# Two token tiles in work at once: norms beside the other tile's matmuls, attention by key blocks inside the other tile's down projection

### Which function is being tuned?

```python
def reference(x, ...):
    x = x + 0.5 * swiglu_ffn(rmsnorm(x, ffn1_norm), w_gate1, w_up1, w_down1)     # d_ff 2816
    x = x + hybrid_mixer(rmsnorm(x, mix_norm), w_in, ..., w_out)
    x = x + 0.5 * swiglu_ffn(rmsnorm(x, ffn2_norm), w_gate2, w_up2, w_down2)
    return rmsnorm(x, final_norm)

def swiglu_ffn(x, w_gate, w_up, w_down):
    return (jax.nn.silu(x @ w_gate) * (x @ w_up)) @ w_down

def hybrid_mixer(h, w_in, q_gain, k_gain, rel_bias, pool_w, pool_scale, w_out):
    proj = h @ w_in                                  # 1024 -> q, k, v, u, 512 each
    a = chunked_attention(q, k, v, q_gain, k_gain, rel_bias)
    p = multiscale_pool(u, pool_w, pool_scale)       # trailing means of 2/4/8/16 frames
    return jnp.concatenate([a, p], axis=-1) @ w_out
```

### What was edited?

The work of two tiles is interleaved. From the third tile on, a round is: gate and up of tile c (with the transposes of tile c-1's third norm between its matmuls), its down projection, gate and up of FFN2 of tile c-1 (with the second norm of tile c), input projection of tile c (with the first norm of tile c+1), down projection of tile c-1 with tile c's attention woven in, output projection of tile c. x has three buffers and the normalized, transposed input two; the result is written over x. Attention goes by key block and pair of heads: a unit has 512 columns for each of two heads, its scores go to two banks, one exponential covers both heads; the bias is multiplied on only for near blocks (it is constant for the far ones). Values come out transposed, 64 rows for each head, and a matmul with ones, of the same width, gives the sums; this removes the transposes and copies after attention. Every sixth down matmul (or thirteenth between pairs of heads) is followed by the scores of one unit and the values of the unit two before. Roots become exp(-0.5 ln). The constants load after the first tile of x. The matmuls of the projections stay as many and as wide.

```diff
-SPAIR = ((0, 1), (2, 3), (6, 7))
...
+UNITS = (
+    (NEAR, ((3, 0, 1), (-1, 1, 1), (0, 0, 2))),
+    (FAR, ((-4, 4, 1), (-2, 2, 3))),
+    (NEAR, ((1, 0, 2), (2, 0, 2))),
+    (FAR, ((-3, 3, 2), (0, 2, 2))),
+    (FAR, ((-1, 2, 3), (1, 2, 1))),
+)
+NPAIR = 4
+NPT = 4
+MIX_ORDER = (4, 5, 6, 7, 0, 1, 2, 3)
...
+    stages = [("gu", 0, 0), ("dn", 0, 0), ("gu", 1, 0), ("pr", 0, 0), ("dn", 1, 0), ("wo", 0, 0), ("pr", 1, 0),
+              ("gu", 0, 1), ("dn", 0, 1), ("wo", 1, 0)]
+    for c in range(2, NT):
+        stages += [("gu", c, 0), ("dn", c, 0), ("gu", c - 1, 1), ("pr", c, 0), ("dn", c - 1, 1), ("wo", c, 0)]
+    stages += [("gu", NT - 1, 1), ("dn", NT - 1, 1)]
...
-        xres2 = sb("xres", [128, 2, NS, D], F32)
-        junk = sb("junk", [128, D], BF16)
+        xres = sb("xres", [128, 3, NS, D], F32)
         st = sb("st", [128, 48], F32)
         xn = sb("xn", [128, 2, D], BF16)
-        hT = sb("hT", [128, NDC, T], BF16)
+        hT = sb("hT", [128, 2, NDC, T], BF16)
...
+        def weave(c):
+            out, at, n = {}, 8, len(units_of(c))
+            for k in range(n + 2):
+                out[at] = k
+                p = last_of_pair(c, k - 2)
+                at += 13 if 0 <= p < NPAIR - 1 else 6
+            return out
...
+            def norm_rows(i, n, of, before):
+                for ts in range(NS):
+                    e.wait_ge(of, before + ts + 1)
+                    squares(i, n, ts)
+                    root(n, ts, 1)
...
+                    if kind == NEAR:
+                        m = near_index(c, n)
+                        if m >= 2:
+                            e.wait_ge(v_pt, near_done(m - 2))
+                        e.activation(out=expS[:, m % 2, :, 0:w], in_=scores, func=AF.Exp, scale=0.125).then_inc(a_exp, 1)
+                    else:
+                        if U >= NPT:
+                            e.wait_ge(p_pv, U - NPT + 1)
+                        e.activation(out=PT[:, U % NPT, :, 0:w], in_=scores, func=AF.Exp, scale=0.125).then_inc(a_exp, 1)
...
+                def inverse(p):
+                    P = NPAIR * c + p
+                    e.wait_ge(p_pv, unit0(c) + (p + 1) * per)
+                    if p >= 2:
+                        e.wait_ge(v_att, P - 1)
+                    else:
+                        e.wait_ge(v_qk, 8 * c + 8)
+                    e.activation(out=rr[:, p % 2, :], in_=bank[3], func=AF.Ln).then_inc(a_lnd, 1)
+                    e.wait_ge(a_lnd, P + 1)
+                    e.activation(out=rr[:, p % 2, :], in_=rr[:, p % 2, :], func=AF.Exp, scale=-1.0).then_inc(a_rec, 1)
...
-            for i in range(NT):
-                ffn(i, 0)
-                for ts in range(NS):
-                    e.wait_ge(v_xf, (4 * i + 1) * 4 + ts + 1)
-                    std(4 + ts, xres2[:, i % 2, ts, :])
-                mixer(i)
-                for ts in range(NS):
-                    e.wait_ge(v_xw, (2 * i + 1) * 4 + ts + 1)
-                    std(8 + ts, xres2[:, i % 2, ts, :])
-                ffn(i, 1)
-                if i + 1 < NT:
-                    for ts in range(NS):
-                        norm1_piece(i + 1, ts)
...
+            for c in range(2, NT):
+                gate(c, 0, NT, 0, 0)
+                norm_rows(c, 1, v_xf, rows_of_down(c, 0) + 4)
+                gate(c - 1, 1, c + 1, 12, NFC - 1)
+                project(c)
+                attend(c)
+                final_batch(c - 1)
+                norm_rows(c, 2, v_xw, 8 * c + 4)
...
+            def gate_up(i, f, trans, j0, free, count):
+                F = ffns.index((i, f))
+                u0 = unit_at["gu", i, f]
+                h = hT[:, i % 2]
+                e.wait_ge(v_hT, piece(i, 2 * f, 3) + 1)
                 for j in range(NFC):
                     n = F * NFC + j
                     lo = (j % 2) * 128
                     gu, uu = u0 + 2 * (j // 2), u0 + 2 * (j // 2) + 1
                     gw, uw = slot(gu, 256), slot(uu, 256)
+                    if trans is not None and j0 <= j < j0 + NS:
+                        if j == j0 and count > 0:
+                            e.wait_ge(free, count)
+                        transposed(*trans, j - j0)
...
+                def scores(n):
+                    p, kind, pieces = todo[n]
+                    U = unit0(c) + n
+                    if n == 0:
+                        e.wait_ge(v_hid, F * NFC + NFC)
+                        e.wait_ge(v_qk, 8 * c + 8)
+                        e.wait_ge(a_v, 4 * c + 4)
+                    else:
+                        e.wait_ge(a_exp, U)
+                    for kb, d0, nd, at in columns_of(pieces)[0]:
+                        sl = (4 * c + kb) % 8
+                        for hh in range(2):
+                            pr = hh * 64
+                            ins = e.matmul(bank[hh][:, at * 128:(at + nd) * 128],
+                                           lhsT=kT[pr:pr + 64, p, sl * 128:(sl + 1) * 128],
+                                           rhs=qn[pr:pr + 64, p, (kb + d0) * 128:(kb + d0 + nd) * 128], start=True, stop=True)
+                    ins.then_inc(p_S, 1)
...
+                    placed = columns_of(pieces)[0]
+                    for m_, (kb, d0, nd, at) in enumerate(placed):
+                        sl = (4 * c + kb) % 8
+                        to = slice((kb + d0) * 128, (kb + d0 + nd) * 128)
+                        begin, end = first and m_ == 0, last and m_ == len(placed) - 1
+                        for hh in range(2):
+                            h = 2 * p + hh
+                            ins = e.matmul(bank[2][hh * 64:hh * 64 + 64, to], lhsT=V[:, sl, h * 64:h * 64 + 64],
+                                           rhs=PT[:, U % NPT, hh, at * 128:(at + nd) * 128], start=begin, stop=end,
+                                           skip_group_check=True)
+                        for hh in range(2):
+                            ins = e.matmul(bank[3][hh * 64:hh * 64 + 64, to], lhsT=ones[:],
+                                           rhs=PT[:, U % NPT, hh, at * 128:(at + nd) * 128], start=begin, stop=end,
+                                           skip_group_check=True)
+                    ins.then_inc(p_pv, 1)
...
+                def woven(m):
+                    if m in steps:
+                        k = steps[m]
+                        if k < len(todo):
+                            scores(k)
+                        if k >= 2:
+                            values(k - 2)
...
+                            for fl in range(4):
+                                fc = 4 * k + fl
+                                ins = e.matmul(bank[4 + ts], lhsT=hid[:, fc, ts * 128:(ts + 1) * 128], rhs=w[:, fl, :],
+                                               start=(fc == 0), stop=False)
+                                if ts == NS - 1 and fl == 3:
+                                    ins.then_inc(p_wd, 1)
+                                m += 1
+                                woven(m)
...
-            norm(0, 0)
-            for i in range(NT):
-                ffn(i, 0, nothing)
-                norm(i, 1)
-                mixer(i)
-                norm(i, 2)
-                if i + 1 < NT:
-                    def next_norm(k):
-                        if k == 0:
-                            e.wait_ge(v_xf, (2 * i + 1) * 8 + 4)
-                        transposed(i + 1, 0, k)
-                    ffn(i, 1, next_norm)
-                else:
-                    ffn(i, 1, nothing)
...
+            for c in range(2, NT):
+                e.wait_ge(v_xw, 8 * (c - 1) + 4)
+                gate_up(c, 0, (c - 1, 2), 3, v_xw, 8 * c)
+                e.wait_ge(v_xw, 8 * c)
+                e.wait_ge(v_hT, piece(c - 1, 2, 3) + 1)
+                down(c, 0, -1)
+                gate_up(c - 1, 1, (c, 1), 3, v_xf, rows_of_down(c, 0) + 8)
+                e.wait_ge(v_hid, (ffns.index((c - 1, 1)) + 1) * NFC)
+                project(c, (c + 1, 0) if c + 1 < NT else None)
+                e.wait_ge(a_ln, 8 * c + 8)
+                e.wait_ge(a_pool, 4 * c + 4)
+                down(c - 1, 1, c)
+                mix(c, None)
```

More of the change, by code:

```diff
@@ L24 @@
 UTILE = 2 * UFF + UMIX
-SPAIR = ((0, 1), (2, 3), (6, 7))
+NEAR, FAR = "near", "far"
+UNITS_FIRST = (
+    (NEAR, ((0, 0, 2), (1, 0, 2))),
+    (FAR, ((0, 2, 2), (1, 2, 1))),
+    (NEAR, ((2, 0, 2), (3, 0, 1))),
+)
[5 more added lines that the diff above has]
+    (FAR, ((-1, 2, 3), (1, 2, 1))),
+)
+NPAIR = 4
+NPT = 4
+MIX_ORDER = (4, 5, 6, 7, 0, 1, 2, 3)
 def build_program(S):
@@ L152, in released @@
         def released(u):
[L154 to L178, removed]
+            kind, i, f, k = units[u]
+            if kind == "gu":
+                return (p_gate if k % 2 == 0 else p_up), ffns.index((i, f)) * NFC + 2 * (k // 2) + 2
@@ new lines, in released, with piece, rows_of_down, units_of @@
+            return (p_wo0, 2 * i + half + 1) if blk == 0 else (p_wo, (2 * i + half) * 4 + 4)
+        def piece(i, n, ts):
```

(294 more changed lines are left out.)

507 lines of the change are left out of this document (237 added, 270 removed).

### What did one profiled run look like?

One profiled execution on the slowest core, in us unless ns is written; L12 is line 12 of the kernel. 1 busy time (PEld: TensorE's weight loads), 2 busy tenths in 40 slices (PEclk: granted clock), 3 DMA queues, 4 the chain that ended last, 5 costly groups with the idle time before them and its releaser, 6 DMA issues.

```text
span 2828.4 us, 38771 instructions; the slowest of 8 cores (2823.3 to 2828.4 us)
## 1 busy us (share of the span) xinstructions
PE 2578.8 (91%) x13632; PEld 1260.1 (45%) x13632; DVE 960.4 (34%) x1476; ACT 897.9 (32%) x1674; POOL 339.1 (12%) x646
## 2 busy tenths in 40 slices
PE   3988999889998899988999989988899989998898
PEld 1444444444444444454444544445444454444543
DVE  1144231542315413163232532326222353223522
ACT  2143231532306323162231621316213162142521
POOL 1110111001110011100111011110111101111010
PEclk9996999879998799977999789997899969999699
DMA  9982999629995399954999459993599936998276
GB/s 190 150 124 48 147 162 185 110 48 149 168 179 98 60 148 171 177 86 74 147 182 168 71 90 148 185 158 61 102 149 187 151 53 115 146 177 136 46 124 115
DMA packets 102041, 366.62 MB, mean 130 GB/s; under 512 B 11232, under 2 KB 11488, under 8 KB 101728
## 3 DMA queue, kind: packets, MB, share of 16 engines
q0 software_dynamic: 92448, 327.39, 72.7%
q1 hardware_dynamic: 9408, 36.75, 3.9%
HBM read 674.68 MB, written 16.78 MB: 244 GB/s over the span
## 4 chain that ended last, share of the span: by engine, by line
PE 74%; DVE 8%; issue 7%; ACT 5%; DMA 5%; DVEq 0%; ACTq 0%; SPq 0%; POOLq 0%
PE ps L575 20%; PE ps L579 20%; PE ps L591 11%; PE ps L607 8%; DMA wr<-w 4%; PE ps L617 3%; PE ps L754 3%; PE ps L703 2%; PE ps L767 2%; PE ps L549 2%; DVE PT L477 2%; PE ps L637 1%; DVE xn L382 1%; PE ps L718 1%; DMA xres<-x 1%
## 5 line engine op out<-in xcount | busy, mean ns | idle before, releaser
L575 PE MATMUL ps<-hT,wr 128*128 128x512 bf16 x2816 | 679.9, 385 | 28.8 <-DVE hT L388 16.1
L579 PE MATMUL ps<-hT,wr 128*128 128x512 bf16 x2816 | 671.8, 382 | 0.0
L218 POOL DMA_DIRECT2D wr<-w x640 | 337.7, 529 | 2453.9 <-PE ps L575 975.5
L417 DVE TENSOR_TENSOR hid<-sg,ps 128x512 bf16<-128x512 f32 x352 | 242.0, 688 | 950.5 <-PE ps L579 896.4
L257 ACT ACTIVATE sg<-ps 128x512 f32<-128x512 f32 x352 | 210.2, 597 | 835.7 <-PE ps L575 835.2
L575 PEld LDWEIGHTS ps<-hT,wr 128*128 128x128 bf16 x2816 | 276.8, 99 | 372.8 <-issue 52.3
L579 PEld LDWEIGHTS ps<-hT,wr 128*128 128x128 bf16 x2816 | 277.6, 99 | 339.7 <-issue 13.4
L591 PE MATMUL ps<-wr,hid 128*128 128x512 bf16 x1408 | 306.5, 379 | 0.0
L237 ACT ACTIVATE junk<-xres 128x1024 bf16<-128x1024 f32 x128 | 133.7, 1045 | 433.4 <-DVE xres L428 323.7
L477 DVE TENSOR_TENSOR PT<-expS,etab 128x640 bf16<-128x640 f32 (+4 forms) x256 | 193.7, 780 | 114.7 <-ACT expS L310 112.9
L607 PE MATMUL ps<-wr,hid 128*128 128x512 bf16 x1024 | 227.1, 379 | 0.0
(11 more groups left out here) (60 smaller groups left out, 1580.2 us busy)
## 6 DMA issues: line engine op xcount, KB each, us to landing
wr<-w POOLq DMA_DIRECT2D x608, 512.0 KB, 8.8
xres<-x SPq DMA_DIRECT2D x8, 2048.0 KB, 29.4
y<-ostage SPq DMA_DIRECT2D x32, 512.0 KB, 10.0
wr<-w POOLq DMA_DIRECT2D x32, 256.0 KB, 8.8
etab<-biasT SPq DMA_DIRECT2D x1, 2560.0 KB, 15.8
gfin_s<-gfin SPq DMA_DIRECT2D x1, 512.0 KB, 5.2
poolw_s<-poolw POOLq DMA_DIRECT2D x1, 128.0 KB, 13.5
cb_s<-cb POOLq DMA_DIRECT2D x1, 64.0 KB, 6.1
```

Of the source, the lines that this page charges most:

```text
L218: e.dma_start(out=wr[:, u % NW, 0:width(u)], in_=w_h[u % UTILE, :, 0:width(u)]).then_inc(s_w[u % NW], 16)
L417: e.tensor_tensor(out=hid[:, j, :], in0=sg[:, j % 2, :], in1=bank[2 + j % 2], op=ALU.mult).then_inc(v_hid, 1)
L575: ins = e.matmul(bank[j % 2], lhsT=gw[:, c, lo:lo + 128], rhs=hT[:, c, :], start=(c == 0), stop=(c == NDC - 1))
L579: ins = e.matmul(bank[2 + j % 2], lhsT=uw[:, c, lo:lo + 128], rhs=hT[:, c, :], start=(c == 0), stop=(c == NDC - 1))
```

### How fast was the old version?

| | |
|---|---|
| time, median of 3 runs | 2828.25 us (2827.4 to 2830.5) |
| profiled execution: its own time | 2829.98 us |
| its span on the slowest core | 2828.4 us (all cores: 2823.3 to 2828.4) |
| TensorE busy, mean granted clock | 2578.8 us (91%), 0.909 |
| VectorE, ScalarE, GpSimd busy | 960.4, 897.9, 339.1 us |
| weight queue, share of the 16 DMA engines | 72.7% |
| chain that ended last | TensorE 74%, VectorE 8%, issue 7%, ScalarE 5%, DMA 5% |

### Faster or slower?

The kernel now needs 11.6% less time.

The changed kernel takes 2501.73 us (median; 2500.68 to 2504.51), the one before 2828.85 us in the same runs: a ratio of 0.8845, 95% interval 0.883 to 0.886, or 327 us less. The forecast was 2520 us, within 2440 to 2605.

What follows compares the result with a forecast made beforehand. TensorE was taken to bound the kernel. Saving 33 to 46 us per tile, times 8, gives 265 to 370; start and end about cancel; 2828 - 305 = 2523, so 2520 us was predicted, 8 in 10 within 2440 to 2605.

Steps and rivals of the forecast that it cites:

- The feed-forward matmuls: FFN1 and FFN2: the change leaves their 1056 matmuls per tile, 228 us, alone.
- weights to keep up: Feed-forward stages: weights arrive in time although the DMA share stands at 1.06, so TensorE never rests.
- The stretch between FFN1 and FFN2: From FFN1's end to FFN2's first matmul: 112 us per tile becomes about 81, or 68 with overlapping head pairs.
- the slow first matmuls: Start of FFN2: its first 8 matmuls take 3.57 us against 1.73; removing this gives 2 us more per tile.
- the 33 to 46 forecast: Whole tile: 33 to 46 us saved, all on TensorE's path; times 8, 265 to 370 us.
- Attention's matmuls: Attention, 61,440 columns per tile: 26 us if head pairs run one after the other, 13 if their array halves overlap.
- the 7 allowed for waits: Projections and weave: 7 us per tile allowed for waits within the shortened stretch between FFN1 and FFN2.
- The strongest way to be slower: Woven stage at clock 0.50: its 38 + 26 us double, total about 3040 us; chance of slower 0.04.
- Start and end: Kernel's ends: the exposed last norm costs about 10 us back; the earlier start gains about as much.
- The last tile's third norm: End of the kernel: this norm stays exposed, about 10 us back.

### Why was the prediction right?

The main cause of the 327 us is the order of the work. Undoing the weave alone (a tile's attention ahead of the other tile's down projection, not between its matmuls) gave back 185 us, putting 13 norms back outside the other tile's matmuls 106 us, and both together about 285 us (by four cores of one die): seven eighths of the gain. The new form of attention is worth nothing without the weave: alone it took 43.1 us per tile, the old one 40.5.

Point by point:

- The feed-forward matmuls were said to stay as they are, 228 us per tile, and weights to keep up. Right: a plain down projection takes 38.1 us after, as its 176 matmuls did at full rate before, and no wait of TensorE for a weight is among the larger ones in the steady rounds, although the queue now takes 79.4% of the engines' span.
- The stretch between FFN1 and FFN2, 112 us per tile, was to become 81 us, or 68 if the two heads of a pair overlap on the array. It became 76 us (the 304.3 us of a round less 228). With the slow first matmuls and other seams gone a tile saves 41.1 us, within the 33 to 46 forecast.
- Attention's matmuls were put at 26 us one after the other, or at 13 overlapped, with the first the likelier. This is the one mis-sized term of a tile: they cost 20 us (a down projection takes 58.1 us with attention woven in, 38.1 without), and overlap is the rule. With both heads of a pair on the same half of the array, in all scores and in the values of 88 of 152 units, the kernel took 2572 us, 70 us more than with a half for each; the added columns cost 71 at 0.2156 us per 512. What the 13 us lacked is another thing: a unit's columns take 0.65 us overlapped, but a woven unit lengthens the stage by 1.0, so some 7 us per tile go where one kind of matmul follows another. In the trace of a unit, about 0.1 us without columns lies at each of its three changes: from down matmuls to scores, from scores to values, and back. The Trainium skill, TensorEngine Tiling (Array Packing), Key Properties, states that changing the tiling mode drains the engine. These gaps agree with that, but no run here took the changes away, so the 7 us are put down to them by the trace alone. That the forecast came within 18 us of the time is thus partly luck: it lay between two values for attention, the first thought likelier, and the second held, with these 7 us on top of the 7 allowed for waits.
- The same section of the Trainium skill states that tiles operate independently. The 70 us agree with it. A run in which a unit's scores, and then its values and sums, were issued for one head ahead of the other, only 9 us slower, adds that heads need not alternate for it.
- 7 us were allowed for waits in the projections and the weave. About that is there, half of it elsewhere: 3.4 us at the start of FFN2's gate and up, where ScalarE finishes four rows of a norm before the first silu, and about 3.7 in the input projection (35.7 us, with 140 matmuls of 0.2156 us and 1.8 us of transposes).
- The strongest way to be slower, the woven stage at clock 0.50, did not come about: the clock there is 1.00. The clock was the smaller part of what the weave is worth in any case: with attention outside it, a unit came every 1.72 us while the granted clock was still 1.00 and every 1.93 us once it was 0.50, against 1.0 us woven in. The larger part is the passing of scores to the exponential and back, which other matmuls now fill.
- Start and end were said to cancel, and they do: eight times 41.1 us is 329, and 327 were measured. The first down projection begins at 112.9 us in place of 126.7, about 14 us gained, with one norm of the next tile already done by then. The last tile's third norm stays exposed as forecast, 9.6 us from its output projection's last matmul (2367.5) to FFN2's first (2377.1). The output projection gained 1.55 us per tile (15.35 to 13.8), since it no longer begins at a low clock. The earlier start, the output projection and the norms that were not put back may be much of the 42 us that the two undone parts leave; none of them was tried by itself.

### What carries over to other kernels?

Where a stage is a chain through two engines, its price is the chain's period and not its matmuls: look for another tile's matmuls to put between the links, at the expense of one more buffer for each. Price the woven work by its columns at full clock, plus about 0.1 us, as here, for each place where the kind of matmul changes, and count two heads of 64 as one where they lie on different halves of the array. A rewrite of the stage's form may be worth nothing by itself; whether the old form could have been woven as well was not tried.

### What did the runs show of the hardware that was not expected?

Matmuls on different halves of the array overlapped without standing next to each other: with a unit's scores, and then its values and sums, issued for one head ahead of the other the kernel was only 9 us slower, where 98 us had been expected if they had to alternate. Their starts in the trace stood side by side all the same. The granted clock stayed at 1.00 through 304 us of dense matmuls (TensorE busy for 296 to 298 of them) on all eight cores at once.
